# Two layers with three attentions: values as weights and pairs of heads in column groups

## What was changed

Each attention is rebuilt in steps of a pair of heads, 16 pairs a phase (`att_pe`, now `for i in range(PAIRS + 2)`).

- Scores: the meta keys now stand first, so that the keys of a tile are one piece of 144, 272 or 400 columns, and two of 264 in tile 3. The scale goes into the queries. Mla's mask goes: four of the unused contraction rows of queries and keys hold the chunks' pattern (`chunk_rows`, a new input moved there by GpSimd's queue). In gqa the keys are split in two halves of 384, one in partitions 0 to 63 and the other in 64 to 127, the queries stand in both, and each half is a product of 64 rows.
- Values: 64 columns of values are the weights and the turned probabilities move, 128 columns; head r of the pair writes partitions 64r to 64r+63 of bank 7. The heads alternate from chunk to chunk. The last chunk has 128 rows, of which all but 16 are zero.
- The result stands with channels on partitions, so the reciprocals of the sums (in fox and mla times the gate, made on GpSimd: `att_pool`) are turned by two products with the identity into columns 128 to 255 of bank 7 (L477). ACT copies them out (factor), and DVE multiplies (L535) into mixT or mixT2.
- The order in a step: scores of pair i, then values and factors of pair i-2, then the turns of pair i-1. Before, the turns stood ahead of the values.
- The turns of mixR and mixG (L1295, L1342) and their copies go.
- In the preparation of mla the meta tokens' queries are carried along; at the end of PROJ2 ACT copies each turned key tile for two groups, and DVE takes half of the query copies.

The core of the diff (new functions; lines that went are in the functions above):

```diff
+        def att_scores(kind, qt, r):
+            lo = 2 * r * BANK + (128 if kind == "gqa" else 248 if qt == 3 else 0)
+            return PS[:, lo:lo + att_width(kind, qt)]
+        def tails(G):
+            return sum(1 for g in range(G + 1) if g >= 2 * PAIRS or g % PAIRS >= 12)
+        def att_pe(pe, kind):
+            for i in range(PAIRS + 2):
+                if i < PAIRS:
+                    G, qt, j = BASE[kind] + i, i // 4, i % 4
                     q0 = qt * P
...
+                    for r in range(2):
+                        h = 2 * j + r
+                        if G >= 1:
+                            pe.wait_ge(sem("probs_ready"), 2 * (G - 1) + r + 1)
+                        s = att_scores(kind, qt, r)
+                        if kind == "gqa":
+                            for half in range(2):
+                                rows = (half * 64, half * 64 + 64)
+                                mm = pe.matmul(s[:, half * 384:half * 384 + 384], gqT[rows[0]:rows[1], h, q0:q0 + P],
+                                               gkD[rows[0]:rows[1], h // 4, :], start=True, stop=True)
                         else:
...
+                            q, k = (fqT, fkT) if kind == "fox" else (mqT, mkT)
+                            n = att_width(kind, qt)
+                            for lo, hi in ((0, 264), (264, 528)) if qt == 3 else ((0, n),):
+                                mm = pe.matmul(s[:, lo:hi], q[:, h, q0:q0 + P], k[:, h, lo:hi], start=True,
+                                               stop=(kind == "mla" or hi < n))
+                            if kind == "fox":
+                                mm = pe.matmul(s[:, n - P:n], C("ident"), C("causal"), start=False, stop=True)
+                        mm.then_inc(sem("scores_ready"), 1)
+                if i >= 2:
+                    p = i - 2
+                    G, qt, j = BASE[kind] + p, p // 4, p % 4
+                    nk = att_chunks(kind, qt)
+                    for r in range(2):
+                        pe.wait_ge(sem(f"probT{r}_out"), G + 1)
+                    if nk > 4:
+                        pe.wait_ge(sem("tails_out"), tails(G))
+                    if G >= 1:
+                        pe.wait_ge(sem("pair_out"), G)
+                    for c in range(nk):
+                        for r in range(2):
+                            h = 2 * j + r
+                            if kind == "gqa":
+                                v = gkv[:, c, 128 + (h // 4) * 64:128 + (h // 4) * 64 + 64]
+                            else:
+                                v = (fv if kind == "fox" else mv)[:, c, h * 64:h * 64 + 64]
+                            pe.matmul(bank(7, 0, P, (64 * r, 64 * r + 64)), v,
+                                      probTs[kind][:, G % 2, r, c * P:c * P + P], start=(c == 0), stop=(c == nk - 1))
+                    pe.wait_ge(sem("rinv_ready" if kind == "gqa" else "scaled_ready"), G + 1)
+                    for r in range(2):
+                        m = 2 * p + r
+                        lhs = rinv[:, m:m + 1].broadcast_to([P, 64]) if kind == "gqa" else \
+                            scaled[:, G % 2, r * 64:r * 64 + 64]
+                        mm = pe.matmul(bank(7, P, P, (64 * r, 64 * r + 64)), lhs, C("ident"), start=True, stop=True)
+                    mm.then_inc(sem("pair_done"), 1)
+                if 1 <= i < PAIRS + 1:
+                    G, qt = BASE[kind] + i - 1, (i - 1) // 4
+                    nk = att_chunks(kind, qt)
+                    for r in range(2):
+                        pe.wait_ge(sem("probs_ready"), 2 * G + r + 1)
+                        if G >= 1:
+                            pe.wait_ge(sem(f"probT{r}_out"), G)
+                        if nk > 4 and r == 0 and tails(G - 1):
+                            pe.wait_ge(sem("tails_out"), tails(G - 1))
+                        for c in range(nk):
+                            to = bank(4 + r, c * P, P) if c < 4 else bank(6, r * 256 + (c - 4) * P, P)
+                            mm = pe.transpose(to, probs[kind][:, G % 2, r, c * P:c * P + P], C("ident"))
+                        mm.then_inc(sem("probs_turned"), 1)
+        def att_act(act, kind):
+            for i in range(PAIRS + 3):
                 if i >= 3:
...
+                    G = BASE[kind] + i - 3
+                    act.wait_ge(sem("pair_done"), G + 1)
+                    if G >= 2:
+                        act.wait_ge(sem("pair_out"), G - 1)
+                    act.activation(factor[:, G % 2, :], bank(7, P, P), ACT.Copy).then_inc(sem("factor_out"), 1)
+                if i < PAIRS:
+                    G, qt = BASE[kind] + i, i // 4
+                    for r in range(2):
+                        m = 2 * i + r
+                        act.wait_ge(sem("max_ready"), 2 * G + r + 1)
+                        if G >= 2:
+                            act.wait_ge(sem("probs_turned"), 2 * (G - 2) + r + 1)
+                        act.activation(probs[kind][:, G % 2, r, 0:att_width(kind, qt)], att_scores(kind, qt, r), ACT.Exp,
+                                       bias=nbias[:, m:m + 1], accum_out=rsum[:, m:m + 1])\
+                            .then_inc(sem("probs_ready"), 1)
+                if 1 <= i < PAIRS + 1:
+                    G, qt = BASE[kind] + i - 1, (i - 1) // 4
+                    nk = att_chunks(kind, qt)
+                    act.wait_ge(sem("probs_turned"), 2 * G + 2)
+                    if G >= 2:
+                        act.wait_ge(sem("pair_done"), G - 1)
+                    if nk > 4:
+                        n = (nk - 4) * P
+                        act.activation(probTs[kind][:, G % 2, :, 512:512 + n],
+                                       bank(6).rearrange("p (r n) -> p r n", r=2)[:, :, 0:n], ACT.Copy)\
+                            .then_inc(sem("tails_out"), 1)
                     else:
...
+                        act.activation(probTs[kind][:, G % 2, 1, 0:nk * P], bank(5, 0, nk * P), ACT.Copy)\
+                            .then_inc(sem("probT1_out"), 1)
+        def att_dve(dve, kind, dest):
+            for i in range(PAIRS + 3):
+                for r in range(2):
+                    if r == 1 and i >= 3:
+                        p = i - 3
+                        G = BASE[kind] + p
+                        dve.wait_ge(sem("factor_out"), G + 1)
+                        dve.tensor_tensor(dest[:, p % 4, p // 4 * P:p // 4 * P + P], bank(7, 0, P),
+                                          factor[:, G % 2, :], ALU.mult).then_inc(sem("pair_out"), 1)
+                    if i < PAIRS:
+                        G, qt, m = BASE[kind] + i, i // 4, 2 * i + r
+                        dve.wait_ge(sem("scores_ready"), 2 * G + r + 1)
+                        dve.tensor_reduce(nbias[:, m:m + 1], att_scores(kind, qt, r), AX, ALU.max, negate=True)\
+                            .then_inc(sem("max_ready"), 1)
+                if 1 <= i < PAIRS + 1:
+                    p = i - 1
+                    G, qt = BASE[kind] + p, p // 4
+                    nk = att_chunks(kind, qt)
+                    n = min(nk, 4) * P
+                    for r in range(2 if nk > 4 else 1):
+                        dve.wait_ge(sem("probs_turned"), 2 * G + r + 1)
+                        if G >= 2:
+                            dve.wait_ge(sem("pair_done"), G - 1)
+                        dve.tensor_copy(probTs[kind][:, G % 2, r, 0:n], bank(4 + r, 0, n)).then_inc(sem(f"probT{r}_out"), 1)
+                    dve.wait_ge(sem("probs_ready"), 2 * G + 2)
+                    dve.reciprocal(rinv[:, 2 * p:2 * p + 2], rsum[:, 2 * p:2 * p + 2]).then_inc(sem("rinv_ready"), 1)
+        def att_pool(pool, kind, gate):
+            for p in range(PAIRS):
+                G = BASE[kind] + p
+                pool.wait_ge(sem("rinv_ready"), G + 1)
+                if G >= 2:
+                    pool.wait_ge(sem("pair_done"), G - 1)
+                pool.tensor_tensor(scaled[:, G % 2, :].rearrange("p (r n) -> p r n", r=2),
+                                   gate[:, p // 4, p % 4 * P:p % 4 * P + P].rearrange("p (r n) -> p r n", r=2),
+                                   bc(rinv[:, 2 * p:2 * p + 2], 64), ALU.mult).then_inc(sem("scaled_ready"), 1)
...
-            for k in range(8):
-                for t in range(4):
-                    mm = pe.transpose(bank(k, t * P, P), mixR[:, t, k * P:k * P + P], ident)
-                mm.then_inc(sem("mix_turned"), 1)
-            pe.wait_ge(sem("mixT_dve"), 4)
-            pe.wait_ge(sem("mixT_act"), 4)
...
-            for k in range(4):
-                for t in range(4):
-                    mm = pe.transpose(bank(k, t * P, P), mixG[:, t, k * P:k * P + P], ident)
-            mm.then_inc(stage("mix2_turned"), 1)
-            pe.wait_ge(*after("mixT2_ready"))
```

More of the change, by code:

```diff
@@ L650, in job_empty @@
             if name == "fq":
-                copy(fqT[0:64, 2 * i, :], bank(A, 0, 512, (0, 64)))
-                return copy(fqT[0:64, 2 * i + 1, :], bank(A, 0, 512, (64, 128)))
```

(15 more changed lines are left out.)

289 lines of the change are left out of this document (111 added, 178 removed).

## The computation

```python
# fox: decay as a bias of the scores, causal mask, 8 heads of 64
decay = cum[:, :, q0:q0 + Q_BLOCK, None] - cum[:, :, None, :kend]
return jnp.where(kpos[None, :] <= qpos[:, None], s + decay, NEG_INF)
# mla: a mask by chunks of 64, 8 heads, 96 wide keys, 64 wide values
return jnp.where(ck[None, :] <= cq[:, None], s, NEG_INF)
# both: scores, softmax, values; then times silu of a gate, and w_out
p = jax.nn.softmax(s, axis=-1).astype(v.dtype)
outs.append(jnp.einsum('bhqk,bkhd->bqhd', p, v[:, :kend]))
fox = fox.reshape(B, L, FOX_WIDTH) * jax.nn.silu(f_gate)
# gqa: 8 heads of 64 on 2 groups of keys, 768 keys, no mask, no gate
o = jnp.einsum('bkgqs,bskd->bqkgd', p, v)
```

## The kernel as it stood

| what | value |
|---|---|
| median of 3 runs | 1996.11 us (1970.07 to 1997.77) |
| profiled execution, time | 1990.84 us |
| its span, first to last instruction | 1989.0 us |
| mean clock granted to TensorE | 0.905 |
| PE busy (matmuls) | 1675.5 us, 84% |
| DVE, ACT, POOL busy | 35%, 22%, 7% |

### One profiled run, no edit

The page is one execution under the profiler, slowest core; times in us unless marked ns, Lnnn a source line. Parts: engine busy times, 40 slices in busy tenths (PEclk is TensorE's granted clock), DMA queues, the critical chain, the costliest instruction groups (busy, mean ns, idle before and its releaser), DMA issues. The chain is left out here.

```text
span 1989.0 us, 39391 instructions
## 1 busy us (share of the span) xinstructions
PE 1675.5 (84%) x17863; PEld 1055.4 (53%) x17863; DVE 688.3 (35%) x1251; ACT 431.9 (22%) x913; POOL 143.3 (7%) x151
## 2 busy tenths in 40 slices
PE   6999998799939998995777887677359999999994
PEld 3447587487425554783777777543334444344431
DVE  1111034425050461555344444422641222312225
ACT  2021123322020002431444544210111100010001
POOL 2000001000001111002222332000000000000000
PEclk9999959859969998996999999989579999999997
DMA  6463500100321112000000000042019999999991
GB/s 242 149 232 134 188 1 1 64 0 1 116 84 44 64 43 85 1 1 16 4 5 4 5 4 5 3 190 85 2 38 428 426 425 414 414 401 402 411 401 64
DMA packets 48150, 278.38 MB, mean 140 GB/s; under 512 B 3592, under 2 KB 6920, under 8 KB 35056
## 3 DMA queue, kind: packets, MB, share of 16 engines
q1 hardware_dynamic: 45440, 262.87, 33.0%
q10 hardware_dynamic: 1296, 8.45, 1.0%
q0 software_dynamic: 1248, 4.54, 0.7%
HBM read 271.65 MB, written 4.19 MB: 139 GB/s over the span
## 5 line engine op out<-in xcount | busy, mean ns | idle before, releaser
L875 PE MATMUL PS<-arena 64*64 64x64 f32 x10368 | 228.9, 223 | 58.0 <-issue 28.9
L875 PEld LDWEIGHTS PS<-arena 64*64 64x64 f32 x10368 | 212.7, 137 | 72.1 <-issue 40.4
L1050 PE MATMUL PS<-ring,arena 128*64 128x512 f32 x288 | 128.3, 595 | 1.1 <-DVE arena L1925 1.1
L465 PE MATMUL PS<-arena 128*128 128x64 f32 (+1 forms) x832 | 128.7, 297 | 0.0
L1052 PE MATMUL PS<-ring,arena 128*64 128x512 f32 x288 | 128.6, 595 | 0.0
L611 PE MATMUL PS<-arena,ring 128*128 128x512 f32 (+1 forms) x368 | 127.4, 509 | 0.0
L465 PEld LDWEIGHTS PS<-arena 128*128 128x128 f32 (+1 forms) x832 | 121.5, 215 | 9.0
L499 DVE TENSOR_REDUCE arena<-PS 128x1 f32<-128x768 f32 (+4 forms) x96 | 63.2, 658 | 181.7 <-PE PS L430 67.7
L562 PE MATMUL PS<-ring,arena 128*128 128x512 f32 (+1 forms) x256 | 109.9, 588 | 2.5 <-ACTq L286 2.5
L649 ACT ACTIVATE arena<-PS 128x512 f32<-128x512 f32 (+5 forms) x80 | 37.1, 491 | 334.4 <-PE PS L611 113.0
L480 ACT ACTIVATE arena<-PS,arena 128x768 f32<-128x768 f32 (+4 forms) x96 | 63.4, 661 | 201.7 <-DVE arena L501 165.4
(11 more groups left out here) (331 smaller groups left out, 2673.7 us busy)
## 6 DMA issues: line engine op xcount, KB each, us to landing
ring<-exp_w_gate SPq DMA_DIRECT2D x18, 2048.0 KB, 14.4
ring<-exp_w_up SPq DMA_DIRECT2D x18, 2048.0 KB, 10.5
ring<-exp_w_down SPq DMA_DIRECT2D x18, 2048.0 KB, 15.3
arena<-exp_w_gate SPq DMA_DIRECT2D x14, 2048.0 KB, 15.7
arena<-exp_w_up SPq DMA_DIRECT2D x14, 2048.0 KB, 11.9
arena<-exp_w_down SPq DMA_DIRECT2D x14, 2048.0 KB, 16.4
ring<-w_ada SPq DMA_DIRECT2D x12, 2048.0 KB, 13.0
ring<-w_in SPq DMA_DIRECT2D x9, 2048.0 KB, 16.0
```

The source lines that it names most:

```text
L465: mm = pe.matmul(bank(ob, h * 64, 64), probT[0:n, g % 2, c * P:c * P + P], v, start=(b == 0), stop=(b == len(keys) - 1))
L875: mm = pe.matmul(PS[o * 64:o * 64 + 64, lo:lo + 64], lhs(d, j, i), rhs(d, j, i), start=(n == 0 and (clear == "each" or clear == "bank" and ...
L1050: pe.matmul(bank(c, 0, 512, (0, 64)), x, unit(u)[:, k, c * 512:c * 512 + 512], start=(n == 0 and k == 0), stop=(n == 1 and k == 3))
```

## A guess before measuring

PE's instructions at the granted clock bound the attentions. Savings of 33 us in fox, 29 in mla, 17.5 in gqa and 11.2 in turns, less 2 added, took 88.5 off 1990.84: 1902, stated as 1905, range 1880 to 1948.

## Timing with the edit

Run time went down by 4.7%.

The changed kernel takes 1894.1 us (median of four runs, 1891.7 to 1900.6) beside 1994.9 for the kernel before (four runs, 1970.1 to 1997.8). The ratio is 0.953, with a 95% interval of 0.945 to 0.961: faster. The forecast was 1905 in a range of 1880 to 1948. The profiled execution took 1900.58 us, so it is the longest of the four, and its span, 1898.8 us, is 90.2 us under the span before (1989.0).

The account below looks back on a forecast made before the run.

Parts of the forecast that it names:

- New products: Attention: a pair's values 0.43 to 1.07 us, gqa 1.28, half of before; gqa scores 0.64 us a head, not 1.35.
- Rival (b): Attention: groups don't overlap at 64 or 128 columns; values and factors double, gqa scores cost 10 us; 1968 us; chance 0.08.
- Switches: Attention steps, whole array to groups and back: 0.1 us each plus exposed first load; 0.35 us a pair, gqa 0.45.
- 0.16 us weighed beside it: Alternative drain time at a switch, by which a 0.27 us pass record outlasts its streaming; sum 7 us higher.
- The new wait: PE waits for DVE's product before the values: 0.48 to 0.24 us fox, 0.7 to 0.45 mla, 0.9 gqa; 31 us in all.
- The clock: Attention stages: clock rises soon after each start; low level costs 4 us more in fox, 7 in mla.
- Rival (a): Fox and mla: clock stays low to the middle of tile 2; 35 us less gain, 1940 us; chance 0.18.
- Rival (c): Attention: DVE later than summed because tiled PE outruns it; 0.4 us more a step, 1925 us; chance 0.10.
- Rival (d): Attention: PE's wait for DVE's product is covered; 1874 us; chance 0.06.
- Rival (e): Attention: waits break PE's stream, clock stays 1.2 GHz through all three stages; slower, 2063 us; chance 0.06.
- The rest: Outside attention: mixed-row turns go, 5.8 and 5.4 us; added 0.7 us in mla's preparation and about 1.2 before gqa.

Follow-up runs that it names:

- turns first: Changed kernel with PE turning pair i-1 before it does the values of pair i-2 in each attention step; 1870.6 us, ratio 0.940.
- one row group: Changed kernel with both halves of a gqa head's scores reading partitions 0 to 63, second half of keys left out; 1910.0 us, one run.
- early table: The turns first kernel plus a one-column exponential on ACT at the start of each attention; 1870.0 us, ratio 0.940.
- two kernels with wide passes: Kernel before, fox and mla value passes of heads 0 to 6 moving 128 columns: 1967.8 us; with 128-column meta products in tiles 0 to 2 too: 1959.4 us.

## Afterwards

### Why the prediction was right, and where it was not

The sign, the size and the mechanism held: less PE work, a clock that is back soon after each start, and one new wait. Against the medians the gain is 100.8 us, where 91 were forecast; in the profiled execution 90.2 against 88.5, which is nearer only by luck: fox and mla came out 7 and 11.5 us shorter than forecast, and the scan took back 16 us that nobody had forecast.

- **New products.** Values at 0.11 us for two passes, scores of a gqa pair at 1.49 us with the switch in it (738.63 to 740.12), turns away: as summed. With the wait removed, the gqa step measured 4.63 us against 4.6. Two readings of the kernel before were off and moved nothing in the sum: fox's last step is 3.20 us (329.14 to 332.34), not 3.07, as its ten value passes take 1.29; and a pair's values cost two passes for each chunk where four stood, as the formula has it, not "one pass where four loads stood". Rival (b) is out: taking the overlap away costs 30 us in the values and 14 in gqa's scores.
- **Switches.** The step of 4.63 us holds 4.05 of streaming (1.28 + 1.28 + 0.21 + 1.28), so switches, exposed loads and the turns' own pitch take 0.58, where 0.45 and some 0.1 stood. Factors and the switch behind them are 0.32 (738.31 to 738.63) with 0.21 of streaming: 0.11 for the switch. The 0.16 us weighed beside it was misread: the pass of 0.27 us in the earlier trace rows has 64 columns, which stream in 0.05, so its record outlasts them by 0.22.
- **The new wait.** It is there, at the place named, for the reason named, in mla and gqa; in fox the rows hardly name it. Its price was mis-sized. From values to values inside one tile, fox's tiles 0 to 3 take 2.62/3.41/4.19/4.98 us in the changed kernel and 2.37/3.24/4.10/4.97 with the turns first (2.33/3.18/4.04/4.90 of PE work were forecast); mla's tiles 1 to 3 take 3.18/3.97/4.75 and 2.79/3.66/4.53 (2.75/3.60/4.46); gqa 5.41 and 4.63. So the wait costs 0.25/0.17/0.09/0.01 in fox, 0.39/0.31/0.22 in mla and 0.78 in gqa. I had 0.12 to 0.23 more in each. My reading, which no run tests, is that I added the switch and the first load, 0.1 each, to a wait in which they are hidden. In mla's last tile I had 0.4 more for DVE's copies. The rows of that tile:

```profile
402.02 1.31 PE L470 MATMUL PS<-arena 128*64 128x128 f32 x20 [0.20 <-DVE arena L535]
...
404.62 1.95 PE L448 MATMUL PS<-arena 128*128 128x264 f32 x8
...
405.49 0.15 DVE L553 RECIPROCAL arena<-arena 128x2 f32<-128x2 f32 x1
405.72 0.71 DVE L540 TENSOR_REDUCE arena<-PS 128x1 f32<-128x528 f32 x1
...
406.77 1.31 PE L470 MATMUL PS<-arena 128*64 128x128 f32 x20 [0.20 <-DVE arena L535]
```

DVE is through its copies and the reciprocal at 405.64, and the first head's four passes have streamed at 404.62 + 0.88 + 0.2 to DVE = 405.7: just in time. Over the stages the wait costs 21.4 us (3.2, 5.9 and 12.3, from turns first), not 31.
- **The clock.** Mis-sized in fox and mla, in the safe direction. I took 4 us for fox and 7 for mla. The low level ended about 3 us behind the wait, in tile 0 (rows at 238.51 and 241.34). Two kernels give the price: one row group, whose fox is that of the change but without the fall, has it 79.5 us long and not 80.7, so the fall costs 1.2 us in fox; in mla the early table is 2.4 us shorter without the fall and 0.9 us of the wait, so the fall costs about 1.5. With the wait (2.5 and 4.7 us less than forecast) that is 5 of the 7 us by which fox was too long in the forecast and 10 of mla's 11.5; the rest lies in the starts and tails of the stages and wasn't taken apart. In gqa the clock was back after 10.5 us, just past the 10 that the prediction named. Rival (a), low to tile 2, had the same idle start for it, and is out: in fox and in mla the low level ended within 7 us wherever the new steps ran, and lasted 58 and 51 us in both profiles of the kernel before. That the narrow, load-bound passes held it down was the reason to prefer the forecast. The two kernels with wide passes show that in mla; in fox they don't test it, as the clock never fell there.
- **Rival (c)** is out by turns first. The Trainium skill (TensorEngine Tiling (Array Packing), PSUM Bottleneck) says that tiling speeds up TensorE and not the emptying of PSUM. Here PE did wait on a reader of PSUM, but the same readers kept up once the order changed: 3.6 us of DVE in a step of 4.63. **Rival (d)**, the wait covered, gave 1874 by the same sum, and the version that covers it measured 1870.6. **Rival (e)**, low throughout, is out: in the three stages of the profiled execution the clock was low for some 17 us of 224.
- **The rest.** The turns' 11.2 us went whole. The additions cost 1.9 and 2.6 us in the profiled execution, 1.2 and 1.4 us more than forecast; the second stretch, 292.0 us in the change, took 289.0 in turns first with the same copies (289.4 before), so part of it varies from execution to execution. Which part wasn't tried.
- **The scan.** Treated as unmoved; between the first two profiles it moved by 17.3 us, more than any term of the sum was off.

### What to carry to other kernels

Before you price a busy stretch, read its granted clock: where it is 0.50 with PE busy throughout, try wider passes, because here they cut mla's low stretch from 51.2 to 3.4 us and the stage by 18, with no work taken away. (In the whole kernel the medians came out 30 and 37 us lower, under 2%.) Look at the start of the stretch in more than one profile, because in fox the same wait was followed by a fall of the clock in one execution and not in the next, and that was worth 22 us in the kernel before. Where a change makes PE wait for a reader of PSUM, look first at what PE has in its queue that doesn't need that reader, and put it in front: a move of thirteen lines gave 23.5 us, and the version with the turns first (1870.6 us) beats both kernels. And profile the same kernel twice before explaining a stage that the change doesn't touch.

### What was not expected of the hardware

PE ran at 1.2 GHz for 58 us in fox and 51 us in mla while it was busy all the time. In mla the same passes with more columns, at nearly the same pitch, left 34.1 us of that, and 3.4 us once the products of 16 columns were widened as well. The same idle 1.85 us at the start of fox was followed by the fall in seven profiles and not in four, with the same passes ahead of it in kernels of both kinds. Column groups give part of their overlap even when the passes are not alternated, at the seam between two groups (2.57 us a step for values and factors, where 24 value passes one after another, the factors in pairs and a switch would take 2.89). And one scan of 11,696 passes took 402.8 to 420.1 us in the executions profiled here, with part of its clock falls at other places each time.
